# A chunk's squares and norm moved into the next round of the loop

**Profile.** The page is one execution under the profiler, slowest core; times in us unless marked ns, Lnnn a source line. Parts: engine busy times, 40 slices in busy tenths (PEclk is TensorE's granted clock), DMA queues, the critical chain, the costliest instruction groups (busy, mean ns, idle before and its releaser), DMA issues.

```text
span 1157.0 us, 18748 instructions; the slowest of 8 cores (1136.7 to 1157.0 us)
## 1 busy us (share of the span) xinstructions
PE 1031.2 (89%) x5978; PEld 491.8 (43%) x6082; DVE 745.0 (64%) x893; ACT 590.7 (51%) x1100; POOL 178.5 (15%) x278
## 2 busy tenths in 40 slices
PE   3579958989797878799899879999999999999997
PEld 2245533444343434344344434444444444444443
DVE  3669996768686878665799655555555555422224
ACT  4648864555655747453476445555555555221111
POOL 3430100211211212120232201111111110000001
PEclk9789987878788989999999989999999999999999
DMA  8545400212211423176989533333333333233322
GB/s 240 142 57 73 66 2 2 30 27 41 29 31 28 83 47 64 20 126 191 306 287 310 167 88 56 55 55 56 56 56 56 55 55 56 91 116 110 110 93 75
DMA packets 55430, 104.46 MB, mean 90 GB/s; under 512 B 22855, under 2 KB 24887, under 8 KB 55303
## 3 DMA queue, kind: packets, MB, share of 16 engines
q1 hardware_dynamic: 39351, 72.29, 20.6%
q0 software_dynamic: 15984, 30.97, 17.4%
HBM read 103.47 MB, written 26.99 MB: 113 GB/s over the span
## 4 chain that ended last, share of the span: by engine, by line
PE 72%; DVE 10%; ACT 6%; issue 6%; DMA 4%; POOL 2%; ACTq 0%; DVEq 0%; SPq 0%; POOLq 0%
PE Fa L905 4%; PE Fb L905 3%; PE Fe L905 3%; PE Fc L905 3%; PE Fh L905 3%; PE Fd L905 3%; PE Fg L905 3%; PE Ff L905 3%; PE Rc L905 3%; PE Rb L905 3%; PE Ra L905 3%; PE Rd L905 3%; PE Fg L1304 2%; PE Rc L1065 2%; PE Fb L1304 2%
## 5 line engine op out<-in xcount | busy, mean ns | idle before, releaser
L1702 DVE SCALAR_TENSOR_TENSOR p5acca<-p5rawa,c_cwf,p5acca 128x512 f32<-128x512 f32 x60 | 45.1, 751 | 47.4 <-ACT p5acca L1327 43.9
L1702 DVE SCALAR_TENSOR_TENSOR p5accc<-p5rawc,c_cwf,p5accc 128x512 f32<-128x512 f32 x58 | 43.6, 751 | 41.8 <-ACT p5accc L1327 38.8
L1702 DVE SCALAR_TENSOR_TENSOR p5accb<-p5rawb,c_cwf,p5accb 128x512 f32<-128x512 f32 x58 | 43.6, 751 | 40.3 <-ACT p5accb L1327 37.3
L1327 ACT ACT_TABLE_LOAD x35 | 44.9, 1283 | 17.1 <-DMA p1xa<-xp 5.1
L1055 PE MATMUL SG<-Rhi,lst_b 128*128 128x512 bf16 x58 | 21.4, 448 | 34.8 <-ACT Mbb L1327 19.5
L768 POOL TENSOR_SCALAR rs<-ss 128x2 f32<-128x2 f32 (+1 forms) x17 | 7.1, 415 | 282.5 <-ACT yn L1327 282.4
L1327 ACT ACTIVATE p6ja<-p6ya 128x1024 bf16<-128x1024 f32 (+1 forms) x9 | 9.5, 1056 | 69.6 <-DVE p6ya L1699 69.6
L1327 ACT ACTIVATE p6jb<-p6yb 128x1024 bf16<-128x1024 f32 x8 | 8.5, 1057 | 62.6 <-DVE p6yb L1699 62.6
L823 POOL TENSOR_TENSOR hT<-hT,dec_all 128x1024 f32<-128x1024 f32 x15 | 31.8, 2119 | 29.5 <-ACT hTb L1327 29.5
L1327 ACT ACTIVATE yn<-t 128x512 bf16<-128x512 f32 x32 | 19.8, 621 | 32.2 <-DVE t L1696 32.1
L1702 DVE SCALAR_TENSOR_TENSOR p2accc<-p2rawc,c_cwx,p2accc 128x2048 f32<-128x2048 f32 x12 | 28.2, 2349 | 9.9 <-ACT p2accc L1327 9.1
(11 more groups left out here) (780 smaller groups left out, 2693.5 us busy)
## 6 DMA issues: line engine op xcount, KB each, us to landing
wd<-w_down_t POOLq DMA_DIRECT2D x22, 256.0 KB, 6.6
ssm_s<-oba SPq DMA_DIRECT2D x8, 512.0 KB, 5.9
ssm_s<-obb SPq DMA_DIRECT2D x8, 512.0 KB, 5.6
y_p<-p6oa SPq DMA_DIRECT2D x8, 512.0 KB, 2.9
y_p<-p6ob SPq DMA_DIRECT2D x8, 512.0 KB, 2.9
wo_fa<-w_out_t SPq DMA_DIRECT2D x6, 512.0 KB, 5.9
p4xa<-xp SPq DMA_DIRECT2D x6, 512.0 KB, 5.8
x_d<-p4ya SPq DMA_DIRECT2D x6, 512.0 KB, 4.6
```

The costliest lines, as they stand in the source:

```text
L1327: e.activation(out=out, in_=in_, func=func, **kw).then_inc(sem, 1)
L1702: e.scalar_tensor_tensor(out=out, in0=in0, scalar=scalar, in1=in1, op0=ALU.mult, op1=op1).then_inc(sem, 1)
```

**Starting point.**

| what | value |
|---|---|
| median of 3 runs | 1147.06 us (1146.88 to 1151.25) |
| the profiled execution's own time | 1158.14 us |
| its span (slowest core, 6) | 1157.0 us |
| spans of the 8 cores | 1136.7 to 1157.0 us |
| the stretch 195 to 515 us (mixer loop), TensorE busy | 278.97 us |
| the same, VectorE busy | 242.26 us |
| the same, ScalarE busy | 181.67 us |
| the same, GpSimd busy | 62.87 us |
| the same, granted clock of TensorE | 0.87 of full |

**Task.**

```python
h_last, h_prev = lax.scan(step, h0, ...)          # h = decay * h + states of the chunk
y_off = jnp.einsum('bclgn,bcgrpn,bclgr->bclgrp', cc, h_prev, jnp.exp(a_cum))
y = (y_diag + y_off).reshape(bsz, l, nh, p)
y = y + ssd_d[:, None] * xs
y = y.reshape(bsz, l, D_SSD) * jax.nn.silu(z)
yg = y.reshape(bsz, l, SSD_GROUPS, D_SSD // SSD_GROUPS)          # two groups of 512
yg = yg * lax.rsqrt(jnp.mean(yg * yg, axis=-1, keepdims=True) + EPS)
y_ssd = (yg.reshape(bsz, l, D_SSD) * ssd_norm_w).astype(u.dtype)
```

**Change tried.** In rounds 2 to 16, ScalarE runs the squares of chunk r - 2 behind the first exponential of the round and the scaling behind the second; before, both ran late in round r - 1, ahead of the state's bf16 copy. Only the last chunk keeps its place. GpSimd does a chunk's power at the start of the next round, ahead of the decay of the state. SyncE issues the transposes a round later.

```diff
@@ sync_program @@
+    def normed_rows(c):
+        e.wait_ge(s.a_yn, 2 * c + 2)
+        e.dma_start_transpose(out=b.x_tok[:, c, :].rearrange("p (k t) -> p k t", k=8), in_=b.yn[:]).then_inc(s.d_yT, 16)
...
-        if r >= 1:
-            c = r - 1
-            e.wait_ge(s.a_yn, 2 * c + 2)
-            e.dma_start_transpose(out=b.x_tok[:, c, :].rearrange("p (k t) -> p k t", k=8), in_=b.yn[:]).then_inc(s.d_yT, 16)
+        if 2 <= r:
+            normed_rows(r - 2)
         for n in WO_LOAD.get(r, []):
             out_weight_row(n)
+    normed_rows(NCH - 1)
@@ pool_program @@
         if 1 <= t < NCH:
+            norm_tail(t - 1)
             decay_state(t)
...
-        if 0 <= t < NCH:
+        if t == NCH - 1:
             norm_tail(t)
@@ scalar_program @@
         if f < NCH:
             decays(f, 0)
+        if 0 <= t - 1 < NCH - 1:
+            squares(t - 1)
         gate_c(ks[0])
         if f < NCH:
             decays(f, 1)
+        if 0 <= t - 1 < NCH - 1:
+            normed(t - 1)
...
-        if 0 <= t < NCH:
+        if t == NCH - 1:
             squares(t)
         if len(ks) >= 2:
             first_tap(ks[1])
-        if 0 <= t < NCH:
+        if t == NCH - 1:
             normed(t)
         if 0 <= t < NCH - 1:
             state_bf16(t)
```

**Predicted.** ScalarE's order at the start of rounds behind one-unit rounds was taken as the bound at the loop's worst place. Five rounds at about 3.0 us give 15 us: 1147 - 15 = 1132 us, range 1122 to 1141 us.

**After the run.** Change in run time: -1.1%.

The changed kernel took 1135.54 us (median of 4 runs, the fastest 1135.06). The ratio to the kernel before is 0.9887, with a 95% interval of 0.9852 to 0.9921: of the 1147 us before, 13 us (9 to 17) are gone. Intervals and ratios compare only executions that were not disturbed; a median beside them can still hold a disturbed one.

The account below looks back on a forecast made before the run.

Parts of the forecast that it names:

- The size and the place: In five rounds behind a one-unit round, about 3.0 us gained each, 15 us in all; nothing counted for the others.
- 0.7 us of small waits: VectorE's small waits behind the start of its taps, some 0.7 us, were to close.
- The state's copy 3.7 us earlier, TensorE's idle 5.2 us down to 1.5 us: Behind one-unit rounds, bf16 copy, first exponential and TensorE's product can start 3.7 us earlier; idle shrinks to about 1.5 us.
- Only part survives: Squares (1.5 us) and norm (1.33 us) now precede the first tap; VectorE's taps start some 2.3 us earlier, at 360.9.
- Nothing for the ten other rounds: First exponential comes earlier there too, but tap and z gate stand behind 2.8 us more work; no gain counted.
- GpSimd's power ahead of the decay costs nothing: On GpSimd, doing the power before the decay costs nothing, since the decayed state is wanted late in the round.
- The way to the other side: Later z gate holds the next projection's bank 2 us in ten rounds: 20 us against 15, 1152 us; slower had 5%.
- No table load is added: On ScalarE, no table load is added, since Square and Identity already run on either side of one.

**Why the prediction was right, and where a step of it missed.**

In this section a round is counted from one completed state to the next, on core 0. The first exponential is the first of ScalarE's two of the segment sums in a round; TensorE's second segment product waits for it. The taps are VectorE's part of the short convolution, the masked weights its product that overwrites the exponentials (`Mb`), the gated value is a chunk's output times its z gate, and the z gate's bank is the PSUM bank that ScalarE reads for the z gate. A one-unit round has one unit of the short convolution, the others two.

The main cause of the measured outcome: before, ScalarE's norm of a chunk, and GpSimd's power that it waits for, stood between the completed state and the next round's first exponential. In the five rounds behind a one-unit round TensorE had nothing else to do and stood still 5.2 us and more. With squares and norm moved for those five chunks alone the kernel took 1134.91 us, with the whole change 1135.54 us, and with the ten other chunks moved alone 1152.12 us, against 1147 to 1149 us before. TensorE's waits for the first exponential fell from 37.4 to 10.7 us. The granted clock is part of the same stalls: before, it was at its lower level for 6.8 us in each of these five rounds, after for 3.4 us in two of them. What share of the gain is the clock's no run separates.

- *The size and the place.* Forecast were 1132 us and 15 us of gain, 3.0 us in each of five rounds. Measured were 1135.5 us; the five rounds gave 15.8 us, 3.2 us each. The size held, but not by its terms alone: the 3.0 us were put together of 2.3 us at the taps and 0.7 us of small waits, while in the round looked at 1.9 us were gained at the taps, 2.1 us at the gated value and 2.7 us at the next state. The rest came behind the steps that the forecast named, and the clock was not in it. The total of 1135.5 us is a gain of the forecast size less a loss that was put at nothing.
- *The state's copy 3.7 us earlier, TensorE's idle 5.2 us down to 1.5 us.* The copy starts 3.55 us earlier after the completed state, and the idle is 1.66 us. It held. (In the four other such rounds the idle was 5.8 us and is 2.25 us.)
- *Only part survives, as squares and norm now stand ahead of the first tap; the taps come 2.3 us earlier.* They come 1.9 us earlier, counted from the completed state (8.95 us instead of 10.83 us), and the gated value 2.1 us earlier in that round (15.84 instead of 17.90 us after the state). It held, a little too large.
- *Nothing for the ten other rounds.* Here a step missed: nine of them took 3.8 us more. 1.7 us of that are two rounds in which TensorE's clock fell behind a wait for the z gate's bank; it had not fallen in any of the nine before. The second exponential does end 1.4 us sooner after the state there (6.23 instead of 7.63 us in the round of chunk 8), but the taps start at the same 8.98 us (8.95 before).
- *GpSimd's power ahead of the decay costs nothing, as the decayed state is wanted late.* This is the step that failed. The decay is GpSimd's multiplication of the state by its decay, 1.9 us. The time at which the decay is needed was right, but not what it runs beside. With the squares in the next round and the power ahead of it, the decay starts 5.8 us after the state's copy instead of 1.2 us, and so on VectorE's masked weights: 2.3 to 2.7 us instead of 1.2 us in eleven rounds, on VectorE's path to the taps. In the four others it fell on a small copy (1.53 to 1.75 us instead of 0.17). Before, it fell on nothing in the rounds behind a one-unit round, and in the others mostly on a small copy (1.86 us instead of 0.16) that had slack: in the round looked at VectorE still waited 0.91 us for the exponential behind it. With the decay alone put later, beside reads of PSUM, the kernel took 1128.00 us, 7.5 us less, so about 20 us instead of 13 us came off the time before. In five of the nine other rounds, with the clock up in both kernels, it took 0.6 to 0.7 us less. That is the price of the collision in a round. The two rounds with the clock falls, which this kernel does not have there, became 2.8 us shorter together, and two others 0.9 us longer.
- *But the order of power and decay cannot simply be turned back.* With the decay first the kernel took 1143.15 us: the norm then waits for GpSimd (12.5 us in eleven places) and the taps are lengthened instead. Within this change the power ahead of the decay earns its place.
- *The way to the other side, a z gate that holds back the next projection's bank by 2 us in ten rounds.* The waits came, 20.9 us in fourteen places, the longest 2.0 us, but they cost little by themselves. With the norm behind the z gate they shrank to 7.7 us and the loop to the last state by 2.2 us only, 1.7 us of it in the two rounds in which the clock no longer fell; with the decay late they stayed at 21.4 us and the kernel became 7.5 us faster. The 20 us of that rival was the sum of a wait whose length did not set the length of the rounds.
- *No table load is added.* 35 before, 35 after.
- *Which half of the move earns.* The forecast put squares, GpSimd's turn and norm together at 3.7 us of path. With the squares and the power back in the old place and only the norm moved, the kernel took 1127.41 us, so the squares were not the price: in the round looked at they start 1.7 us before the state is whole, and the copy still starts 0.24 us after it. The five rounds took 89.0 us there (110.0 before, 94.1 with the whole change) and the nine others 165.9 us, as before.

The Trainium skill, page "SBUF — State Buffer", section "Who interferes with whom", has the rule behind the failed step: a VectorE instruction with two SBUF inputs contends with a GpSimd instruction that reads SBUF, the one that starts first keeps the shared port for its whole length, and the other waits; with at most one SBUF input (and outside the 2-port modes) there is no contention. The traces agree: the masked weights beside the decay end 1.09 us after it instead of running through, while three operations with a PSUM input ran beside it at 0.68, 0.68 and 1.22 us.

What stays open: the parts do not add up exactly (with the five chunks moved alone the nine other rounds took 1.9 us more than before, 1.0 us of it in one round in which the clock fell, the rest unexplained). How the gain of the five rounds divides between the shorter idle and the clock, and why the clock fell behind some waits for the z gate's bank and not behind others as long, no run shows. The norm moved alone and the late decay were not run together.

**What to carry to other kernels.**

Look at what stands between a completed value and the first thing that frees the bottleneck engine; a norm that takes three engines can wait a round, if its work is then placed where its engine idles. When an engine's work is moved in time, ask not only when its result is needed but what it will now run beside: GpSimd's reads of SBUF belong beside VectorE operations that read PSUM. And a long total of waits on the bottleneck engine is not yet a price; the same waits stayed in the kernel that was 7.5 us faster. Look for the granted clock before a small difference is put down to a wait: one fall cost a round 0.7 or 0.9 us here.

**What the runs showed of the hardware.**

- GpSimd's 1.9 us decay lengthened VectorE's masked weights from 1.22 to 2.66 us, two taps from 1.60 to 3.05 us and up to 3.77 us, and a copy of 128x2 from 0.16 to 1.86 us; it did not lengthen operations with a PSUM input.
- It works the other way too: GpSimd's operations on 128x2, 0.19 and 0.71 us alone, took 1.97 and 2.17 us beside VectorE's two-input work.
- Behind an idle of 5.2 us TensorE's two segment products took 1.01 us, behind one of 1.66 us they took 0.59 us, and behind 1.39 us of idle they took 0.59 us as well; over the loop the granted clock rose from 0.95 to 0.98.
- Before, the granted clock fell to 0.50 of full (1.2 GHz) during each of the five idles of 5.2 to 5.8 us and stayed there 6.8 us. In the changed kernel it fell four times for 3.4 us, each time within a microsecond behind an idle of 1.5 to 2.3 us had ended; behind other idles of that length it did not. Eight products of 512 columns that ran at the lower level but for their first 0.4 us took 3.2 to 3.3 us instead of 1.89 us.
- One such fall cost a whole round 0.7 us (19.06 against 18.33 us on another core of the same execution, where the clock stayed up).
- A DMA transpose that was issued at 478.94 us, 1.4 us behind the start of four loads from the other queue, landed after 14.9 us; the median of the kernel's 16 transposes was 3.9 us.
